# The front of a decoder layer laid out anew: norm from untransposed x, keys turned in quarters, memory and pooling work placed behind the search

**Profile.** The page is one execution under the profiler, slowest core; times in us unless marked ns, Lnnn a source line. Parts: engine busy times, 40 slices in busy tenths (PEclk is TensorE's granted clock), DMA queues, the critical chain, the costliest instruction groups (busy, mean ns, idle before and its releaser), DMA issues.

```text
span 1371.8 us, 15515 instructions
## 1 busy us (share of the span) xinstructions
PE 1224.3 (89%) x6111; PEld 573.1 (42%) x6111; DVE 415.5 (30%) x972; ACT 208.4 (15%) x388; POOL 39.5 (3%) x45
## 2 busy tenths in 40 slices
PE   4998673797876999999998999999999999999897
PEld 3774633685663333333333333333333333323332
DVE  2249458401424222322322223222222222313122
ACT  2122331201412001010111101110111101111002
POOL 1012400000000000000000000000000000000000
PEclk9999785578986999999999999999999999999999
DMA  9302360333095999999999999999999999999993
GB/s 376 122 24 92 127 241 1 123 130 123 1 404 220 363 428 428 428 426 428 428 429 426 428 428 428 426 427 428 428 426 428 426 428 428 428 428 428 427 428 147
DMA packets 43906, 452.07 MB, mean 330 GB/s; under 512 B 5436, under 2 KB 5976, under 8 KB 17719
## 3 DMA queue, kind: packets, MB, share of 16 engines
q1 hardware_dynamic: 41407, 437.19, 76.2%
q0 software_dynamic: 2432, 13.89, 2.7%
HBM read 448.68 MB, written 2.61 MB: 329 GB/s over the span
## 4 chain that ended last, share of the span: by engine, by line
PE 67%; DVE 16%; DMA 10%; ACT 3%; issue 2%; POOL 1%; SPq 0%; DVEq 0%; ACTq 0%
PE psum L1072 24%; PE psum L1109 15%; DMA mem<-in_w_up_dram 9%; PE psum L647 4%; PE psum L1059 4%; DVE mem L1905 2%; PE psum L877 2%; PE psum L1026 2%; PE psum L862 2%; DVE mem L1897 1%; DVE mem L1900 1%; PE psum L1050 1%; DVE mem L1695 1%; ACT mem L1434 1%; PE psum L626 1%
## 5 line engine op out<-in xcount | busy, mean ns | idle before, releaser
L1072 PE MATMUL psum<-mem 128*64 128x512 f32 x2048 | 459.4, 600 | 13.9 <-DMA mem<-in_w_up_dram 7.4
L1072 PEld LDWEIGHTS psum<-mem 128*64 128x64 f32 x2048 | 144.3, 138 | 304.8 <-issue 289.9
L1109 PE MATMUL psum<-mem 128*64 128x512 f32 x1024 | 236.9, 600 | 0.0
L1109 PEld LDWEIGHTS psum<-mem 128*64 128x64 f32 x1024 | 66.6, 136 | 133.2 <-issue 112.6
L1897 DVE TENSOR_SCALAR mem<-psum 128x512 f32<-128x512 f32 x32 | 22.1, 692 | 273.1 <-PE psum L1072 273.1
L1434 ACT ACTIVATE mem<-mem 128x512 f32<-128x512 f32 x32 | 20.1, 629 | 471.2 <-DVE mem L1897 471.2
L1228 ACT ACTIVATE mem<-psum 128x512 f32<-128x512 f32 (+8 forms) x119 | 60.3, 530 | 197.9 <-PE psum L647 55.5
L1892 DVE TENSOR_TENSOR mem<-mem,psum 128x528 f32<-128x528 f32 x64 | 45.1, 704 | 144.1 <-PE psum L1059 144.1
L1059 PE MATMUL psum<-mem 128*128 128x264 f32 x256 | 65.5, 398 | 0.0
L1882 DVE TENSOR_SCALAR mem<-mem 128x64 f32<-128x64 f32 x102 | 25.6, 310 | 128.7 <-PE psum L1044 99.4
L1018 PE MATMUL psum<-mem 128*64 128x512 f32 x256 | 62.2, 607 | 2.4 <-DVE mem L1875 2.4
(11 more groups left out here) (299 smaller groups left out, 1017.4 us busy)
## 6 DMA issues: line engine op xcount, KB each, us to landing
mem<-in_w_up_dram SPq DMA_DIRECT2D x128, 2048.0 KB, 30.2
mem<-in_w_down_dram SPq DMA_DIRECT2D x64, 2048.0 KB, 30.5
mem<-in_w_in_dram SPq DMA_DIRECT2D x8, 868.0 KB, 19.4
mem<-in_w_o_dram SPq DMA_DIRECT2D x1, 4096.0 KB, 12.8
mem<-in_cache_mem_k_dram SPq DMA_DIRECT2D x1, 4096.0 KB, 14.7
mem<-in_cache_mem_v_dram SPq DMA_DIRECT2D x1, 4096.0 KB, 15.1
mem<-in_w_mk_dram SPq DMA_DIRECT2D x1, 2048.0 KB, 29.6
mem<-in_w_mv_dram SPq DMA_DIRECT2D x1, 2048.0 KB, 35.1
```

The lines of the kernel that those rows point to most:

```text
L1072: ins = pe.matmul(ps[64 * o:64 * o + 64, :], lhs, w[:, k % 2, g * 1024 + o * 512:g * 1024 + (o + 1) * 512], start=False, stop=(k == 7), sk ...
L1109: ins = pe.matmul(pso[64 * o:64 * o + 64, :], lhs, w[:, k % 4, o * 512:(o + 1) * 512], start=(k == 0), stop=(k == 7), skip_group_check=True)
```

**Starting point.**

| | before |
|---|---|
| measured time, median of 3 (lowest to highest) | 1370.15 us (1370.02 to 1370.71) |
| the profiled execution's own time, its span | 1373.91 us, 1371.8 us |
| TensorE matmul busy | 1224.3 us (89%) |
| VectorE, ScalarE, GpSimd busy | 415.5, 208.4, 39.5 us |
| chain that ended last, by engine | TensorE 67%, VectorE 16%, DMA 10%, ScalarE 3% |
| DMA | 452.07 MB, mean 330 GB/s |

**Task.**

```python
z = einsum('btd,dn->btn', rms_norm(h, norm_mix), w_in)          # 1736 columns
q, k, v, u, qi, ki, wi = split(z)                               # q, k, qi, ki rotated
# prompt: index scores of 8 heads, top 64 of 256 keys, softmax attention over them
# samples: the same over 2049 keys, top 256
score = einsum('bqh,bqhs->bqs', wi * 8**-0.5, relu(einsum('bqhd,bsd->bqhs', qi, ki) * 64**-0.5))
_, sel = top_k(score, topk)
attn = attend_selected(q, k[sel], v[sel])                       # cached K, V by page table
pool = einsum('btgc,gce->btge', window_means(u) - u, pool_w) * pool_scale   # windows 2, 4, 8, 16
h = h + einsum('btc,cd->btd', concat([attn, pool]), w_o)
mk, mv = einsum('bmd,dhe->bmhe', mem, w_mk), einsum('bmd,dhe->bmhe', mem, w_mv)
h = h + mem_attend(rms_norm(h, norm_mem), mk, mv, w_mq, w_mo)   # samples: cached mk, mv
h = h + moe(rms_norm(h, norm_ffn))                              # top 4 of 32 experts, 1024 -> 2x1024 -> 1024
y = rms_norm(h, norm_final)                                     # also returned: new k, v, ki, mk, mv, pooling rows
```

**Modification.** The loads of x, the identity and w_in come first; the squares of x are summed on ScalarE and VectorE from the rows as loaded, and TensorE spreads the reciprocal roots over the partitions by a product with a diagonal ("rs"). The first seven z tiles are made together, block by block of w_in as it arrives; the last three tiles stand between quarters of the keys. Keys are turned a quarter at a time into one of two buffers, all copied by ScalarE, with the sample logits of each quarter right behind; ScalarE also makes the rectified logits from PSUM. Prompt logits stand behind the sample scores. Window means and the scaling of the prompt's probabilities go from VectorE to GpSimd. The prompt's probabilities are turned behind the search; "mk" stands ahead of "spT", "mv" behind "wo". The value products swap operands: the probabilities are the weights, in four groups of 32 columns, with one more turn ("spo") behind. Buffers move accordingly. The diff, cut to its core:

```diff
-    js = [("gainT",)]
-    js += [("xT", k) for k in range(KD)]
-    js += [("ss", 1)]
-    js += [("memT", k) for k in range(0, KD, 2)]
-    prev = None
-    for m in Z_TILES:
-        js.append(("z", m))
-        if prev in ROPED:
-            js.append(("sw", prev))
-        prev = m
-    js += [("kvn",), ("kin",), ("un",)]
+    js = [("xT", k) for k in range(KD)]
+    js += [("gainT",), ("rs",)]
+    js += [("z", m) for m in Z_FIRST]
+    js += [("z", 1), ("sw", 13), ("sw", 9), ("kin",), ("z", 2), ("sw", 10), ("sw", 11)]
+    js += [("z", 3), ("sw", 12), ("sw", 4), ("sw", 0), ("kvn",), ("z", 5), ("sw", 1), ("sw", 2), ("sw", 3)]
     js += [("is", t, g, o) for t in range(2) for g in range(2) for o in range(2)]
-    js += [("wr",)]
-    js += [("mk", 0), ("mk", 1), ("mv", 0), ("mv", 1), ("mkT", 0), ("mkT", 1)]
+    js += [("wr",), ("z", 6)] + [("kt", i) for i in range(8)] + [("z", 7), ("z", 8), ("un",), ("st",)]
+    js += [("kt", i) for i in range(8, 16)]
+    js += [("sl", 0, 0), ("sl", 0, 1)] + [("kt", i) for i in range(16, 24)]
+    js += [("sl", 1, 0), ("sl", 1, 1), ("sc", 0)] + [("kt", i) for i in range(24, 32)]
+    js += [("sl", 2, 0), ("sl", 2, 1), ("sc", 1), ("sl", 3, 0), ("sl", 3, 1), ("sc", 2), ("sln",), ("sc", 3), ("scn",)]
     js += [("lg", t, g, o) for t in range(2) for g in range(2) for o in range(2)]
-    js += [("kt", i) for i in range(16)]
-    js += [("pT", 0, 0, 0), ("pT", 0, 0, 1)]
-    js += [("kt", i) for i in range(16, 24)]
-    js += [("pT", 1, kt, g) for kt in range(2) for g in range(2)]
-    js += [("kt", i) for i in range(24, 32)]
-    js += [("pv", 0), ("pv", 1)]
-    js += [("st",)] + [("pw", g) for g in range(4)]
-    for c in range(4):
-        js += [("sl", c, 0), ("sl", c, 1)]
-        if c >= 1:
-            js += [("sc", c - 1)]
-    js += [("sln",), ("sc", 3), ("scn",)]
     for r in range(8):
         js += [("vt", 2 * r), ("vt", 2 * r + 1), ("cnt", r)]
+    js += [("pT", 0, 0, g) for g in range(2)] + [("pT", 1, kt, g) for kt in range(2) for g in range(2)]
+    js += [("pv", 0), ("pv", 1)]
+    js += [("pw", g) for g in range(4)]
     js += [("mb", c, s) for c in range(4) for s in range(2)] + [("mbn",)]
+    js += [("memT", k) for k in range(0, KD, 2)]
+    js += [("mk", 0), ("mk", 1)]
     js += [("spT", s, g) for s in range(2) for g in range(4)] + [("spn",)]
-    js += [("spv",)]
+    js += [("spv",), ("spo",)]
     js += [("wo", m) for m in range(KD)]
     js += [("ss", 2)]
+    js += [("mkT", 0), ("mkT", 1), ("mv", 0), ("mv", 1)]
...
+            first = group_at["first"]
+            load(at(first, P), consts["first"][:, 0:P], "ident_in")
+            for t in range(2):
+                load(x_nat[:, t, :], x_prompt[0, t * P:(t + 1) * P, :], "x_in")
             load(x_nat[0:TS, 2, :], x_sample.rearrange("b s d -> (b s) d"), "x_in")
-            load(at(group_at["first"], width["first"]), consts["first"], "consts_in")
...
-            load(mem_nat, mem_prompt[0].rearrange("(t p) d -> p t d", p=P), "mem_in")
             for k in range(KD):
                 load(w_in_sb[k], w_in[0, k * P:(k + 1) * P, :], f"w_in{k}")
-            load(w_mk_sb, w_mk[0].rearrange("(k p) h e -> p k (h e)", p=P), "w_mk_in")
-            load(w_mv_sb, w_mv[0].rearrange("(k p) h e -> p k (h e)", p=P), "w_mv_in")
+                if k == 1:
+                    load(at(first + P, width["first"] - P), consts["first"][:, P:], "consts_in")
+            load(at(group_at["causal"], width["causal"]), consts["causal"], "causal_in")
...
-            wait_filled(sp, "z", 8)
-            load(at(group_at["causal"], width["causal"]), consts["causal"], "causal_in")
             wait_drained(sp, "sw", 3)
             load(at(group_at["rows"], width["rows"]), consts["rows"], "row_tables_in")
-            wait_filled(sp, "sln")
+            wait_filled(sp, "vt", 15)
             load(w_o_sb, w_o[0].rearrange("(k p) n -> p k n", p=P), "w_o_in")
-            wait_filled(sp, "spn")
-            load(km_raw, cache_mem_k[0].rearrange("b (t p) h e -> p b t (h e)", p=P), "km_in")
+            wait_filled(sp, "pv", 1)
+            load(mem_nat, mem_prompt[0].rearrange("(t p) d -> p t d", p=P), "mem_in")
+            load(w_mk_sb, w_mk[0].rearrange("(k p) h e -> p k (h e)", p=P), "w_mk_in")
+            wait_filled(sp, "pw", 3)
+            load(w_mv_sb, w_mv[0].rearrange("(k p) h e -> p k (h e)", p=P), "w_mv_in")
             wait_filled(sp, "spv")
-            load(vm, cache_mem_v[0].rearrange("b (t p) h e -> p b t (h e)", p=P), "vm_in")
             load(at(group_at["late"], width["late"]), consts["late"], "late_tables_in")
-            wait_filled(sp, "wo", 7)
+            wait_filled(sp, "spo")
             load(w_mq_sb, w_mq[0].rearrange("(k p) h e -> p k (h e)", p=P), "w_mq_in")
             load(w_mo_sb, w_mo[0].rearrange("h e n -> e h n"), "w_mo_in")
+            wait_filled(sp, "wo", 7)
+            load(vm, cache_mem_v[0].rearrange("b (t p) h e -> p b t (h e)", p=P), "vm_in")
+            wait_filled(sp, "mv", 1)
+            load(km_raw, cache_mem_k[0].rearrange("b (t p) h e -> p b t (h e)", p=P), "km_in")
...
+                if q == 1:
+                    store_keys(pool)
+            store_pool_state(pool)
...
+            pool.wait_ge(S("selected"), 1)
+            for g in range(4):
+                wait_drained(pool, "z", 5 + g)
+            for g in range(4):
+                src = UT[:, g, 0:16 + TP]
+                for n in range(g + 1):
+                    d = 1 << n
+                    lo = 2 * d - 1
+                    dst = pool_a if n % 2 == 0 else pool_b
+                    linked(pool.tensor_tensor(dst[:, lo:], src[:, lo:], src[:, lo - d:16 + TP - d], ALU.add))
+                    src = dst
...
+            for t in range(2):
+                pool.wait_ge(S("sums_inverted"), t + 1)
+                pool.tensor_tensor(prob[t], prob[t], stat[:, 16 + 8 * t:24 + 8 * t].unsqueeze(2).to_broadcast(
+                    [P, NH, P * (t + 1)]), ALU.mult).then_inc(S("prob_p_ready"), 1)
+            store_memory(pool)
...
+            b = take(pe, "rs")
+            pe.wait_ge(S("ones_set"), 1)
+            pe.wait_ge(S("xdiag_ready"), 3)
+            for r in range(3):
+                w = ROWS[r]
+                ins = pe.matmul(b[:, r * P:r * P + w], ones[0:w, :], xdiag[0:w, r, 0:w], start=True, stop=True)
+            done(ins, "rs")
...
+            zb = [take(pe, "z", m) for m in Z_FIRST]
+            for k in range(KD):
+                pe.wait_ge(S(f"w_in{k}"), 16)
+                pe.wait_ge(S("xn_ready"), k + 1)
+                for b, m in zip(zb, Z_FIRST):
+                    ins = z_rows(b, m, k)
+                    if k == KD - 1:
+                        done(ins, "z", m)
...
+            z_tile(6)
+            for i in range(8):
                 turn_keys(i)
...
+            z_tile(7)
+            z_tile(8)
...
+            for i in range(8, 16):
+                turn_keys(i)
...
+            sample_logits(0)
+            for i in range(16, 24):
+                turn_keys(i)
+            sample_logits(1)
+            sample_score(0)
+            for i in range(24, 32):
+                turn_keys(i)
+            sample_logits(2)
+            sample_score(1)
+            sample_logits(3)
+            sample_score(2)
...
+            for t in range(2):
+                memory_product("mk", t, w_mk_sb)
...
-            for n in range(TS):
-                s, b4 = n // 4, n % 4
-                o = b[0:HD, n * NH:(n + 1) * NH]
+            for s in range(2):
                 for pg in range(NPG):
-                    pe.matmul(o, V2[:, n * NPG + pg, :], spT[:, s, pg, 32 * b4:32 * b4 + NH],
-                              start=(pg == 0), stop=False)
-                ins = pe.matmul(o, vflat[0:1, n * HD:(n + 1) * HD], pnew[0:1, s, 32 * b4:32 * b4 + NH],
-                                start=False, stop=True)
+                    for b4 in range(4):
+                        n = 4 * s + b4
+                        pe.matmul(b[32 * b4:32 * b4 + 32, s * HD:(s + 1) * HD], spT[:, s, pg, 32 * b4:32 * b4 + 32],
+                                  V2[:, n * NPG + pg, :], start=(pg == 0), stop=False, skip_group_check=True)
+                for b4 in range(4):
+                    n = 4 * s + b4
+                    ins = pe.matmul(b[32 * b4:32 * b4 + 32, s * HD:(s + 1) * HD], pnew[0:1, s, 32 * b4:32 * b4 + 32],
+                                    vflat[0:1, n * HD:(n + 1) * HD], start=False, stop=True, skip_group_check=True)
...
+            pe.wait_ge(S("w_mv_in"), 16)
+            for t in range(2):
+                memory_product("mv", t, w_mv_sb)
...
+            act.wait_ge(S("x_in"), 48)
+            for t in range(2):
+                act.activation(x_sq, x_nat[:, t, :], ACT.Square, accum_out=stat[:, 48 + t:49 + t]
+                               ).then_inc(S("squared"), 1)
...
+            act.activation(stat[:, 52:55], stat[:, 48:51], ACT.Sqrt, bias=stat[:, 61:62], scale=1.0 / D
...
```

(252 more changed lines are left out.)

390 lines of the change are left out of this document (149 added, 241 removed).

**Forecast.** The front was taken as one chain up to the unchanged, DMA-filled expert stream, so its gain is the kernel's. -50 + 14 + 9 - 14 = -41 gave 1329 us, range 1308 to 1350.

**Effect.** Faster: a run takes 2.8% less time than it did.

The changed kernel took 1331.14 us (median of 4 runs, 1330.02 to 1331.91) beside 1370.09 us of the kernel before: ratio 0.9717, 95% interval 0.970 to 0.9734. The forecast was 1329 us, range 1308 to 1350.

A forecast was written before the change was run, and what follows sets the result against it.

The forecast's parts named there:

- z was to start: Front: with x and the identity landing first and squares summed beside the transposes, z can start near 16 us.
- The scores were to start: Front: only 11 z tiles with their swaps stand ahead, about 46 us, so the index scores start near 62.
- The key quarters: Beside VectorE's top-64: quarters cycle some 14 us each, the last turned near 117, the search starting near 141: -50.
- The first memory product: Ahead of the turning of the sample probabilities, at a clock that is low after the search: +14 us.
- The second product: Second memory product, with the turns of keys, in a TensorE gap of 6.3 us before the queries: +9 us.
- The value products and the output product: Behind the search: value products 15 us with the extra turn instead of 25.5, output product gaining from warmer clock: -14.

**Why the time was right, and where two of its steps were wrong.**

The main cause: the front is one chain up to the start of the expert stream, and two things shortened it. The search for the samples' top 256 starts 30.6 us earlier (161.7 instead of 192.3 us), and 24.8 us of that stand already where the index scores start (66.9 instead of 91.7 us). And the value products with swapped operands take 7.0 us instead of 27.8. The memory products, which the prompt's top-64 had hidden and which now stand open, took some 18 us back. Runs show the parts: with the first norm put back the kernel took 1340.69 us, with the last three z tiles ahead of the scores 1342.41 us, with the value products put back 1355.96 us, beside 1331.14 us. The forecast of 1329 us came within 2 us of it, but by two steps that were wrong by 19 and 11 us and opposite in sign, with smaller misses beside them. That they cancelled is luck.

- z was to start near 16 us instead of 33: it started at 15.7. In the old norm squares, a sum on TensorE, root and reciprocal stand in a row; in the new one ScalarE's squares of the untransposed x (2.1 us) run beside the transposes. Putting the old norm back moved z to 24.9 us and the search back by 7.9 us; the kernel took 9.6 us longer in all (10.6 between the profiled executions, 2.8 of them behind the memory attention, at a lower granted clock). The other 8 us of z's start come with the loads and with what stood between; that part is read from the trace and was not run alone.
- The scores were to start near 62 us. They started at 66.9: TensorE took 51 us for the 11 tiles, swaps and turns, not the 46 of the forecast. The last tile shows 5.4 us instead of 3.6, where the granted clock was 0.75 (60.2 to 66.9 us), and between 46.2 and 60.2 us TensorE stood idle for 2.3 us.
- The key quarters were to be turned beside VectorE's top-64, the last near 117 us, and the search to start near 141. This is the step that failed: the last was turned by 134.7, and the search started at 161.7, a gain of 30.6 us where 50 were forecast. The pace of the quarters was not it: the copies of the last three started 15.4 and 11.4 us apart, where 14 were forecast. The forecast priced gathers, copies and turns and left out the rotation of the eight banks. The samples' head weights, a product of 0.4 us ahead of the first quarter, fill a bank that VectorE reads only behind its top-64; the seventh key block takes the same bank and TensorE stood idle for 19.4 us. With that product alone moved behind the first quarter, the search started at 147.3 and the kernel took 1314.49 us. The 6 us still missing to 141 were not split: in that run the scores started 4.4 us later than forecast, and a second wait for the same reading of VectorE held the second quarter for 6.9 us.
- The first memory product was to cost 14 us, at a clock still low from the search. It took 14.00 us at a granted clock of 1.00, the length of half the products before, and cost less: 9.7 us of the gain were lost between the search and the turning of probabilities. The first sample group's probabilities were ready 9.1 us before TensorE turned to them, the second's 7. The second product was to cost 9 us and cost 8.3. With seven eighths of both products left out the kernel took 1316.43 us, 15 us less.
- The value products and the output product were to gain 14 us. From the turning of the sample probabilities to the end of the output product the kernel gained 24.8: 20.8 in the value products with their extra turn, 1.9 in the output product, and 2.2 in the turning itself, at a granted clock of 1.00 instead of 0.62, which was not in the sum. The term that was mis-sized is the value products: 15 us forecast, 7.0 measured. The forecast took the pace of score products with 512 moving columns, 64 instructions in 7.5 us, or 0.12 us each, for products with 64. The trace has 128 of them in 1.99 us, 0.016 us each. Nor do the 15 us follow from that pace: the products are 256 instructions, which would take 30 us by it. With the value products put back alone the kernel took 24.8 us longer than the changed one; put alone into the kernel before, the new form took the time from 1371.34 to 1352.07 us. The Trainium skill (TensorEngine Tiling (Array Packing), Performance Considerations) advises this swap with column tiling where the moving side is short, up to four times for 32 columns; here TensorE's busy time fell from 25.5 to 4.3 us, 5.9 times less. At a granted clock of 1.00 the pace alone agrees with four: 32 instructions of the old form took 2.00 us, 128 of the new 1.99. The rest is the lower clock, at which the old form ran most of its way (0.51 from 263 to 287 us).
- A gain of 5.1 us from the queries on was not forecast. Most of it goes with the granted clock: the queries took 14.25 us instead of 16.05 (1.00 beside 0.90), the sum of squares of the norm ahead of the experts 3.80 us instead of 5.49 (1.00 beside 0.70), and the stretch from the gathering of the experts' tokens to their first product 7.2 us instead of 8.3 (0.71 beside 0.50). This part is not tied to the change by any run: with the old norm, or with the last three z tiles ahead of the scores, the sum of squares took 5.49 us again.

In sum, forecast: -50 + 14 + 9 - 14 = -41. Read at the marks: -30.6 + 9.7 + 8.3 - 24.8 - 5.1 = -42.5.

**What to carry to other kernels.**

Where results rotate through a fixed set of buffers, a move of work is priced with the order of the buffers too: for each early job ask who drains it and behind what, for the job eight places later waits for that. Here a product of 0.4 us held back gathered keys for 19.4 us; moving it started the search 14.4 us earlier and took 16.7 us off the time. A sum that comes out right can hide two misses; reading the gain mark by mark shows them.

**What the runs showed of the hardware that was not expected.**

A busy TensorE can lose its clock. Put back into the changed kernel, the value products with 8 moving columns ran with matmuls busy for 23.00 of 23 us, and the granted clock was 0.50, the lower of its two levels (1.2 of 2.4 GHz), though it had been 1.00 for the 18 us of memory products and turns just ahead. With 64 moving columns on four column groups it stayed at 1.00. But these products were over within 6 us, and the old form too had 1.00 for its first 4 us, so no run shows whether the new form would hold the clock for longer. Busy time by stretch, kernel before, then the changed kernel (stretch, its length, busy us and instructions of TensorE, weight loads, VectorE, ScalarE, GpSimd, then granted clock, DMA share, GB/s):

```profile
259.00:263.00 4.00, 3.98 (x66) 3.96 (x66) 0.00 (x0) 0.00 (x0) 0.00 (x0) 1.00 0.74 243
263.00:287.00 24.00, 23.53 (x211) 23.13 (x210) 0.37 (x2) 0.00 (x0) 0.00 (x0) 0.51 0.36 136
```

```profile
235.00:243.00 8.00, 5.20 (x276) 4.35 (x275) 0.92 (x3) 0.67 (x3) 0.00 (x0) 1.00 0.09 26
243.00:272.00 29.00, 28.67 (x128) 24.21 (x128) 3.30 (x8) 0.00 (x0) 0.00 (x0) 1.00 0.42 153
```

The Trainium skill (TensorE: Matmul & The Clock Gate, What's actually happening) says that the clock follows how busy TensorE was of late; by the profile's own busy time this stretch speaks against it, so here its busy share was no guide to the clock.

One instruction with 8 moving columns is nearly as long as one with 64: 203 ns on average in the kernel before (259 to 263 us), 220 ns in the changed one, both at a granted clock of 1.00. The Trainium skill (TensorEngine Tiling (Array Packing), Instruction Overhead) says that a matmul with one column takes as long as one with 60; with 8 and 64 columns the trace nearly agrees.

In the middle of the new value products TensorE halts with no releaser in the profile: 0.97 us in the changed kernel, 0.64 to 0.82 us in three of its variants, 3.68 us with the products alone in the kernel before, and twice, 1.29 and 1.44 us, with seven eighths of the memory products left out. What it is stays open.
